# Expert weights in 8 KB descriptors, with the four gate and up chunks rearranged

## The edit

Gate and up chunk q now holds one matrix only, in the order gate rows 0 to 511, up rows 0 to 511, gate rows 512 to 1023, up rows 512 to 1023, with four neighbouring rows (8 KB) on one partition. A down chunk has two neighbouring rows (8 KB) on one partition. The transposes pick their columns to match. A gate or up chunk is one load instead of two, so the counts of its semaphore halve. The sigmoid of the gate may start after the third chunk, and the second product for the hidden values waits for the fourth.

```diff
             def load_gu(q, e):
-                for part, w in ((0, w_gate), (1, w_up)):
-                    dst = e_raw[:, q, part * D:(part + 1) * D].rearrange("p (k n) -> p k n", k=2)
-                    src = w[bass.ds(e, 1), 2 * q * P:2 * (q + 1) * P, :].rearrange("a (p k) n -> p (a k) n", p=P)
-                    sp.dma_start(dst, src).then_inc(e_full[q], 16)
+                w, half = (w_gate, w_up)[q % 2], q // 2
+                src = w[bass.ds(e, 1), half * H:(half + 1) * H, :].rearrange("a (p k) n -> p (a k) n", p=P)
+                sp.dma_start(e_raw[:, q, :].rearrange("p (k n) -> p k n", k=4), src).then_inc(e_full[q], 16)
 
             def load_down(q, e):
-                src = w_down[bass.ds(e, 1), 2 * q * P:2 * (q + 1) * P, :].rearrange("a (k p) n -> p (a k) n", p=P)
+                src = w_down[bass.ds(e, 1), 2 * q * P:2 * (q + 1) * P, :].rearrange("a (p k) n -> p (a k) n", p=P)
...
-                        gu_split(2, b * 32 + 64, b * 4 + 3)
-                        gate(par, b * 4 + 4, b)
-                        gu_split(3, b * 32 + 64, b * 4 + 4)
+                        gu_split(2, b * 16 + 32, b * 4 + 3)
+                        gate(par, b * 4 + 3, b)
+                        gu_split(3, b * 16 + 32, b * 4 + 4)
...
-            def hidden(par, n):
+            def hidden(par, n, used):
 
                 dve.wait_ge(sgd, n)
                 v.tensor_tensor(hid[:], ps[:, par, 0:F], sg[:], ALU.mult).then_inc(a_h, 1)
                 dve.wait_ge(a_h, n)
+                dve.wait_ge(gu_used, used)
                 v.tensor_tensor(hid[:], ps[:, par, F:2 * F], hid[:], ALU.mult).then_inc(hd, 1)
...
             def rows_transpose(slot):
                 for k in range(KT):
-                    pair_k = xg[:, slot, k // 2 * 2 * P:(k // 2 + 1) * 2 * P].rearrange("t (p w) -> t w p", w=2)
-                    cols_k = pair_k[:, k % 2, :]
+                    half_k = xg[:, slot, k // 4 * H:(k // 4 + 1) * H].rearrange("t (p w) -> t w p", w=4)
+                    cols_k = half_k[:, k % 4, :]
                     last = t.transpose(ps[:, 2, k * P:(k + 1) * P], cols_k, ident[:])
...
             def hidden_transpose():
                 for f in range(FT):
-                    last = t.transpose(ps[:, 3, f * P:(f + 1) * P], hid[:, f * P:(f + 1) * P], ident[:])
+                    pair_f = hid[:, f // 2 * 2 * P:(f // 2 + 1) * 2 * P].rearrange("t (p w) -> t w p", w=2)
+                    last = t.transpose(ps[:, 3, f * P:(f + 1) * P], pair_f[:, f % 2, :], ident[:])
...
                 pe.wait_ge(gu_lo, b * 4 + (q + 1))
-                for kk in range(2):
-                    k = 2 * q + kk
-                    for part in range(2):
-                        mv = slice(part * D + kk * F, part * D + (kk + 1) * F)
-                        last = three(ps[:, par, part * F:(part + 1) * F], xT_hi[:, par, k * P:(k + 1) * P], xT_lo[:, par, k * P:(k + 1) * P],
-                                     e_hi[:, q, mv], e_lo[:, q, mv], k == 0, k == KT - 1)
+                part = q % 2
+                for kk in range(4):
+                    k = q // 2 * 4 + kk
+                    mv = slice(kk * F, (kk + 1) * F)
+                    last = three(ps[:, par, part * F:(part + 1) * F], xT_hi[:, par, k * P:(k + 1) * P], xT_lo[:, par, k * P:(k + 1) * P],
+                                 e_hi[:, q, mv], e_lo[:, q, mv], k == 0, k == KT - 1)
```

More of the change, by code:

```diff
@@ L433, in _ @@
                             sp.wait_ge(gu_lo, b * 4 + (4 + q + 1))
-                            sp.sem_inc(e_full[q], 32)
+                            sp.sem_inc(e_full[q], 16)
                     e_down = expert_of(b + 1)
@@ L740, in _ @@
             for q in range(4):
-                gu_split(q, 32, None)
+                gu_split(q, 16, None)
             act.wait_ge(s_tab, 1)
@@ L747, in _ @@
             for q in range(3):
-                gu_split(q, 64, q + 1)
-            gate(0, 4, None)
-            gu_split(3, 64, 4)
+                gu_split(q, 32, q + 1)
+            gate(0, 3, None)
+            gu_split(3, 32, 4)
             for q in range(2):
@@ L758, in _ @@
                         for q in range(2):
-                            gu_split(q, b * 32 + 64, b * 4 + (q + 1))
+                            gu_split(q, b * 16 + 32, b * 4 + (q + 1))
                         h_hi(b)
-                        gu_split(2, b * 32 + 64, b * 4 + 3)
-                        gate(par, b * 4 + 4, b)
-                        gu_split(3, b * 32 + 64, b * 4 + 4)
+                        gu_split(2, b * 16 + 32, b * 4 + 3)
+                        gate(par, b * 4 + 3, b)
+                        gu_split(3, b * 16 + 32, b * 4 + 4)
                         for q in range(2):
@@ L1180, in _ @@
                 gu_split(q, 4 + q + 1)
-            hidden(0, 1)
+            hidden(0, 1, 4)
             gu_split(3, 8)
@@ L1193, in _ @@
                         gu_split(2, b * 4 + 7)
-                        hidden(par, b + 1)
+                        hidden(par, b + 1, b * 4 + 4)
                         gu_split(3, b * 4 + 8)
```

## The program it belongs to

```python
xb = xt[tok_buf].reshape(n_blocks, BLOCK_ROWS, d)          # 128 rows x 1024
def expert_block(args):
    xblk, e = args
    a = xblk @ w_gate[e]                                    # 1024 x 512
    u = xblk @ w_up[e]                                      # 1024 x 512
    return (jax.nn.silu(a) * u) @ w_down[e]                 # 512 x 1024
yb = lax.map(expert_block, (xb, blk_e)).reshape(n_rows, d)
yb = yb * w_buf[:, None]
out = jnp.zeros_like(xt).at[tok_buf].add(yb)
```

## Where the time went without the edit

| | |
|---|---|
| time, median of 3 runs | 1762.74 us (1762.12 to 1768.11) |
| time of the profiled execution | 1762.71 us |
| its span in the profile | 1760.9 us |
| TensorE, VectorE, ScalarE, GpSimd busy over the span | 90%, 76%, 39%, 19% |
| DMA packets, bytes | 167572, 352.07 MB |
| of these under 8 KB | 167542 |
| granted TensorE clock, mean | 0.961 |

### One profiled run, no edit

The page is one execution under the profiler, slowest core; times in us unless marked ns, Lnnn a source line. Parts: engine busy times, 40 slices in busy tenths (PEclk is TensorE's granted clock), DMA queues, the critical chain, the costliest instruction groups (busy, mean ns, idle before and its releaser), DMA issues.

```text
span 1760.9 us, 21630 instructions
## 1 busy us (share of the span) xinstructions
PE 1587.8 (90%) x7040; PEld 1290.2 (73%) x7040; DVE 1336.4 (76%) x1152; ACT 682.0 (39%) x574; POOL 339.0 (19%) x208
## 2 busy tenths in 40 slices
PE   2799999999999997997989965999999999999981
PEld 2688888888888885775777854788887777777861
DVE  5687869678696878349435446999999999899984
ACT  4401121121111202214213122777776766676762
POOL 1100000000000000000000002255454444345440
PEclk9999999999999998998999975999999999999995
DMA  7413323142232315423426253999999999999945
GB/s 267 142 54 115 107 94 108 60 131 83 84 107 95 107 48 194 128 72 120 132 85 201 101 203 124 348 366 371 373 360 361 361 351 358 359 352 356 370 143 208
DMA packets 167572, 352.07 MB, mean 200 GB/s; under 512 B 17229, under 2 KB 90957, under 8 KB 167542
## 3 DMA queue, kind: packets, MB, share of 16 engines
q1 hardware_dynamic: 150838, 309.71, 49.9%
q0 software_dynamic: 16704, 41.98, 7.9%
HBM read 323.84 MB, written 46.66 MB: 210 GB/s over the span
## 4 chain that ended last, share of the span: by engine, by line
PE 59%; DMA 18%; DVE 13%; issue 4%; ACT 4%; POOL 1%; DVEq 0%; SPq 0%; POOLq 0%; ACTq 0%
PE ps L1220 18%; PE ps L1222 18%; PE ps L1221 18%; DMA e_raw<-in_w_down_dram 15%; DVE e_lo L1148 3%; ACT e_hi L723 2%; DMA xg<-d_h,g_idx 2%; DVE e_lo L1144 2%; PE ps L1276 2%; DVE macc L836 1%; PE ps L1394 1%; PE ps L1342 1%; DVE s L951 1%; DVE conf L942 1%; DVE f_o L1210 1%
## 5 line engine op out<-in xcount | busy, mean ns | idle before, releaser
L1220 PE MATMUL ps<-A_hi,w_hi 128*128 128x512 f32 x1024 | 402.9, 393 | 23.8 <-DVE A_lo L931 13.0
L1221 PE MATMUL ps<-A_lo,w_hi 128*128 128x512 f32 x1024 | 401.0, 392 | 0.0
L1222 PE MATMUL ps<-A_hi,w_lo 128*128 128x512 f32 x1024 | 400.9, 392 | 0.0
L1144 DVE TENSOR_TENSOR e_lo<-e_raw,e_hi 128x2048 fp32r<-128x2048 f32 x136 | 309.0, 2285 | 12.4 <-ACT e_hi L717 10.8
L921 DVE SCALAR_TENSOR_TENSOR conv_acc_b<-glu,colc,conv_acc_b 128x1024 f32<-128x1024 f32 x232 | 298.0, 1285 | 10.4 <-DVE rows L913 0.3
L717 ACT CAST e_hi<-e_raw 128x2048 fp32r<-128x2048 f32 x136 | 259.7, 1912 | 61.3 <-PE ps L1222 56.1
L1220 PEld LDWEIGHTS ps<-A_hi,w_hi 128*128 128x128 f32 x1024 | 194.0, 189 | 66.9 <-issue 17.8
L1221 PEld LDWEIGHTS ps<-A_lo,w_hi 128*128 128x128 f32 x1024 | 194.1, 190 | 40.7 <-issue 0.5
L1222 PEld LDWEIGHTS ps<-A_hi,w_lo 128*128 128x128 f32 x1024 | 193.8, 189 | 40.6
L1220 PE MATMUL ps<-e_hi,xT_hi 128*128 128x512 f32 x528 | 212.6, 403 | 0.0
L1222 PE MATMUL ps<-e_hi,xT_lo 128*128 128x512 f32 x528 | 206.9, 392 | 0.0
(11 more groups left out here) (227 smaller groups left out, 2025.5 us busy)
## 6 DMA issues: line engine op xcount, KB each, us to landing
e_raw<-in_w_gate_dram SPq DMA_DIRECT2D x132, 512.0 KB, 5.5
e_raw<-in_w_up_dram SPq DMA_DIRECT2D x132, 512.0 KB, 12.4
e_raw<-in_w_down_dram SPq DMA_DIRECT2D x66, 1024.0 KB, 14.0
w_raw<-in_w_in_dram SPq DMA_DIRECT2D x56, 512.0 KB, 4.3
stream<-in_w_ada_dram SPq DMA_DIRECT2D x48, 512.0 KB, 5.7
xn<-in_x_dram SPq DMA_DIRECT2D x8, 512.0 KB, 7.0
d_short<-conv_acc_a POOLq DMA_DIRECT2D x8, 512.0 KB, 4.0
d_gate_a<-gate_st POOLq DMA_DIRECT2D x8, 512.0 KB, 2.9
```

What stands on the lines that cost most here:

```text
L1144: v.tensor_tensor(e_lo[:, q, :], e_raw[:, q, :], e_hi[:, q, :].bitcast(F32), ALU.subtract).then_inc(gu_lo, 1)
L1220: t.matmul(dst, st_hi, mv_hi, start=first, stop=False)
L1221: t.matmul(dst, st_hi, mv_lo, start=False, stop=False)
L1222: return t.matmul(dst, st_lo, mv_hi, start=False, stop=last)
```

## Expected

The prediction took the weight stream to bound the expert stage, with TensorE and VectorE some 6% behind. Saving 0.4 us a block over some 27 blocks, 11 us, gave 1751 us, range 1736 to 1766 us.

## Timing with the edit

The kernel now needs 0.59% more time.

The kernel takes 1775.07 us (median of 13 runs, 1769.17 to 1780.68) against 1763.76 us before (median of 13 runs): a ratio of 1.0059 with a 95% interval of 1.0043 to 1.0075. It is slower by 0.6%, some 11 us.

What follows compares the result with a forecast made beforehand.

Steps and rivals of the forecast that it cites:

- What bounds the stage: Expert stage: bound by the weight stream most of the time, 19.2 us a block, TensorE and VectorE some 6% behind.
- What the change saves: Weight stream: half the packets, so half of a fixed 3 to 10% of packet time goes, 0.3 to 0.8 us a block.
- From there to the time: Expert stage: 0.4 us a block over some 27 blocks takes 11 us off, with a floor of 18.0 us a block.
- The way to the other side: Eight row transposes: 16-byte stride adds 1.2 us a block, TensorE bounds at 19.5 us, near 1773 us; slower with 0.12.
- The hidden transposes' loads: TensorE, hidden transposes: wider stride adds 0.07 x 4 = 0.3 us a block, hidden while the stream is the bound.
- the earlier sigmoid: ScalarE: the sigmoid starts one chunk sooner, which only shortens idle time; no size given.

## Looking back

### Why the prediction was wrong

**The outcome.** The change made the kernel slower by 0.59% (0.43 to 0.75%), 1775.07 us against 1763.76 us; 1751 us in a range of 1736 to 1766 us had been forecast. The main cause: among 8 KB weight packets the indirect DMA that gathers the rows of a block lands 1.7 us later (median 10.3 us from issue instead of 8.6), and that landing lies in a loop over two blocks (output rows, scatter, gather, landing, row transposes, products, the next output rows but one) that already took 36.7 us, 18.4 us a block, beside a pace of 18.6 us a block in the early and 19.2 us in the later part of the stage. After the change 22 blocks in a row went at the pace of this loop, 19.1 us a block. With the packets alone put back to 4 KB, and the new layout and order kept, the landing was 8.8 us and the kernel took 1765.9 us. With the packets at 8 KB and the gather issued ahead of the scatter that held it up, it took 1754.95 us.

**What bounds the stage: half right.** The prediction named the weight stream, with TensorE and VectorE 6% behind. The stream was a bound: taking the gather out of the loop in the kernel before changed nothing (1764.77 against 1763.41 us). But a second bound was not named, and it was nearer than the 18.0 us a block of TensorE: the loop through the gather, at 18.4 us. TensorE already waited 10.9 us for gathered rows, 15 times, in the trace of before.

**What the change saves: right in size.** A saving of 0.3 to 0.8 us a block was estimated from half of 3 to 10% of the packet time, shares that no row shows (half of 3% of 15.5 us is 0.2 us and not 0.3). The engines' time per MB fell from 43.6 to 42.4 us from 1300 to 1400 us, so 6.29 MB a block are worth 6.29 x 1.2 / 16 = 0.47 us; from 1150 to 1680 us it fell from 43.1 us to 41.9 us, and to 42.2 us in a second trace, which is 0.3 to 0.5 us a block. With the gather taken out of the loop a saving of this kind did reach the time: 1754.95 us, 4 us above the forecast.

**From there to the time: the step that failed.** The prediction took the middle value of 0.4 us a block over 27 blocks as 11 us off the time, with 18.0 us a block as the ceiling, as if everything else that uses the DMA engines stayed as it was. It did not: the landing of the gather grew, and with it the loop that then set the pace, so none of the saving reached the time. The gather and the scatter go through the same 16 engines (from 1150 to 1680 us of the changed kernel the weights' queue holds 86.4% of them and the queue of gathers and scatters 10.9%). A weight packet now holds an engine for 0.308 us instead of 0.162 us; if the 128 rows of a gather are spread evenly, 8 to an engine, and each waits behind one weight packet, that is 8 x 0.146 = 1.2 us more (an estimate from these rows), of the 1.7 us measured. By the Trainium skill, DMA: Bandwidth & Descriptors, section "Queues, rings and completion order", each engine takes turns between the queues it has work for, a whole packet at a time, and such a packet is typically some 9 to 17 descriptors. The later landing agrees in direction; no run here shows the turns themselves, nor whether a packet of the profile is one in this sense. So it is shown that longer packets make the gather land later, and argued why. By the Trainium skill, Perfetto Trace Analysis, section "DMA Optimizations", batching small transfers into larger ones, 2 KB into 4 KB or 8 KB for example, "can dramatically improve throughput"; here the step from 4 to 8 KB gave 2 to 3% of engine time and, alone, a slower kernel.

**The clock: no clear part of the loss.** In the kernel after, TensorE stood idle for 2.55 us before the row transposes at 1414.79 us, and the granted clock then fell for a while (start and duration of matmuls, then the stretch with its clock of 0.57):

```profile
1414.79 1.23 PE L1394 MATMUL ps<-ident,xg 128*128 128x128 f32 x8 [2.55 <-DMA xg<-d_h,g_idx]
...
1416.09 0.54 PE L1221 MATMUL ps<-e_lo,xT_hi 128*128 128x512 f32 x1
...
1419.73 0.39 PE L1221 MATMUL ps<-e_lo,xT_hi 128*128 128x512 f32 x1
```

```profile
1416.00:1420.00 4.00, 4.00 (x13) 3.11 (x12) 2.55 (x2) 1.01 (x1) 3.05 (x3) 0.57 1.01 369
```

0.57 is near the lower of the clock's two levels (1.2 and 2.4 GHz). From 1416.09 to 1419.73 us nine matmuls took 3.64 us, where nine at 0.227 us, the distance at full clock a little later, take 2.04: 1.6 us lost. Each of the two traces of the changed kernel has two such falls from 1124 to 1700 us, about 3 us in all, behind waits of 2.1 to 2.6 us for gathered rows; the kernel before has none there. But the kernel before has one earlier in the stage, after a wait of 3.46 us for the hidden values that ended at 1118.09 us:

```profile
1116.00:1120.00 4.00, 1.92 (x5) 1.53 (x6) 4.00 (x3) 1.44 (x1) 0.00 (x0) 0.58 1.02 409
1120.00:1124.00 4.00, 4.00 (x12) 3.13 (x11) 3.64 (x4) 0.40 (x1) 0.00 (x0) 0.56 1.02 323
```

There twelve matmuls took 5.28 us instead of 2.7: 2.6 us lost. The changed kernel has the same wait, 3.44 us up to 1124.40 us, and no fall behind it, and none follows its 2.24 us ahead of 1226.13 us. So the length of the wait alone does not decide whether the clock falls, and from 1100 to 1700 us the clock cost the two kernels about the same, some 3 and 2.6 us. The changed kernel with 4 KB packets has no such fall there, so a part of what the short packets gave back may be clock; no run separates it.

**The way to the other side: the right side, the wrong cause.** A slowing of the row transposes by their 16-byte stride had been named, with 1773 us. Their weight loads take 209 ns after and 208 before, their matmuls 291 and 293 ns. The time came close by chance. The hidden transposes' loads did rise, 140 to 202 ns, 0.25 us a block, as counted. Of the earlier sigmoid only a shorter idle time of ScalarE had been expected: its wait ahead of the sigmoid, 25.0 us from 1100 to 1690 us before, is gone, and the way from the row transposes to the output rows is as long as it was (19.81 and 19.94 us). With 4 KB packets the new order as a whole is worth between 0.03 and 0.24% to the worse.

**What stays open.** The stage is 6 to 8 us longer in the traces, the median 11 us; the difference lies ahead of the stage in the one trace of before and may be variation. How landing time grows with the share of long packets was seen at three points only (none 8.6 us, a third of the bytes 9.6 us, all 10.3 us). And it is not in step with the time: with only the down chunks in 8 KB pieces the gather landed 1.0 us later, and the kernel was faster, 1759.23 us against 1763.41 us, with ScalarE's wait for down weights down from 69.1 to 22.9 us and TensorE's for gathered rows up from 11.3 to 12.7 us only.

### What to carry to other kernels

Before making a bulk transfer's packets longer, look for the small latency-bound transfers that share its engines, and at what waits for their landing: a gather that lands 1.7 us later cost more here than 2 to 3% of weight-stream time gave. A wait of a few tenths of a microsecond per block on a second input (10.9 us over 28 blocks here) can be the sign of a second bound, and then it decides what the first bound's relief is worth. Issue the small transfer early first (alone worth nothing here), then lengthen the packets: the two together took 1754.95 us against 1763.41 us.

### What the runs showed of the hardware that was not expected

Packets of 8 KB in place of 4 KB shortened the engines' time per MB by only 2 to 3% (43.1 to 41.9 and 42.2 us), but raised the landing of a gather of 128 rows from 8.6 to 10.3 us and its longest from 9.0 to 12.6 us (10.4 and 12.4 us in a second trace). The weight load of a transpose took 208 and 209 ns where its source is read at strides of 8 and 16 bytes (row transposes), and 202 ns at 8 bytes against 140 ns at unit stride (hidden transposes). An idle gap of 2.55 us on TensorE was followed by some 4 us at a granted clock of 0.57, and one of 3.44 us in the same trace by none: the 4 us from 1124 us on have 1.00.
